# RWKV-7 scan, state steps: the product with the state as one 128x128 matmul, and the 128-row sums issued behind the 64x64 ones

**Profile.** How to read it: one execution, slowest core, us unless ns; L and a number is a source line. 1 busy time by engine, 2 the same in 40 slices (tenths; PEclk the granted TensorE clock), 3 DMA queues, 4 the chain that set the end, 5 groups by cost and what they waited for, 6 DMA issues and landing times.

```text
span 2417.6 us, 56027 instructions; the slowest of 8 cores (2398.5 to 2417.6 us)
## 1 busy us (share of the span) xinstructions
PE 2027.9 (84%) x21611; PEld 1145.6 (47%) x21611; DVE 1446.6 (60%) x3550; ACT 1236.6 (51%) x3109; POOL 826.6 (34%) x1534
## 2 busy tenths in 40 slices
PE   3887788787999978888999788777779999888898
PEld 2464444565544534444545444354445555544344
DVE  2565566556556666667665757656566555666632
ACT  2455455676655545555445544355555565555312
POOL 1332233442333323333443333332323333233332
PEclk9999799777899979999999989966669999899999
DMA  7369433992456474444666645422133443544585
GB/s 157 54 98 174 67 48 54 137 148 42 65 86 91 63 146 70 72 72 68 120 94 112 131 70 82 70 45 36 23 72 62 83 71 71 107 83 69 85 155 117
DMA packets 94828, 209.79 MB, mean 87 GB/s; under 512 B 40521, under 2 KB 42722, under 8 KB 94534
## 3 DMA queue, kind: packets, MB, share of 16 engines
q0 software_dynamic: 49744, 165.96, 44.6%
q1 hardware_dynamic: 44822, 40.26, 6.3%
HBM read 356.30 MB, written 15.82 MB: 154 GB/s over the span
## 4 chain that ended last, share of the span: by engine, by line
PE 61%; DVE 17%; ACT 12%; issue 7%; DMA 2%; POOL 2%; DVEq 0%; ACTq 0%; SPq 0%; POOLq 0%
PE ps L185 57%; PE ps L188 4%; ACT L191 3%; DVE s_dense L208 2%; DVE s_M L201 2%; ACT s_dense L191 2%; ACT s_XZY L194 1%; DVE s_xt L208 1%; DVE s_XZY L205 1%; DVE s_R L205 1%; DVE s_dense L217 1%; ACT s_xnb L191 1%; DVE s_SBK L205 1%; DMA s_R<-ck 1%; ACT s_rn L191 1%
## 5 line engine op out<-in xcount | busy, mean ns | idle before, releaser
L185 PE MATMUL ps<-s_xnT,s_ring 128*128 128x512 bf16 (+1 forms) x4384 | 943.2, 354 | 50.5 <-DVE s_dense L208 26.5
L185 PEld LDWEIGHTS ps<-s_xnT,s_ring 128*128 128x128 bf16 x4384 | 400.3, 103 | 300.0 <-issue 76.3
L224 POOL DMA_DIRECT2D s_ring<-wall x284 | 164.2, 579 | 667.5 <-PE ps L185 644.4
L194 ACT CAST s_XZY<-ps 128x256 bf16<-128x256 f32 (+2 forms) x816 | 256.9, 336 | 241.3 <-PE ps L185 238.0
L191 ACT ACT_TABLE_LOAD x153 | 196.3, 1283 | 178.8 <-PE ps L185 150.9
L205 DVE TENSOR_TENSOR s_XZY<-ps,s_XZY 128x128 bf16<-128x128 f32 (+1 forms) x672 | 175.1, 283 | 124.1 <-ACT s_XZY L194 93.4
L185 PE MATMUL ps<-s_XZY 64*64 64x64 bf16 (+1 forms) x4704 | 185.5, 211 | 53.6 <-DVE s_XZY L205 40.4
L191 ACT ACTIVATE s_dense<-ps 128x512 f32<-128x512 f32 (+1 forms) x208 | 120.4, 582 | 209.1 <-PE ps L185 201.5
L208 DVE SCALAR_TENSOR_TENSOR s_dense<-s_dense,ps 128x512 f32<-128x512 f32 (+2 forms) x176 | 116.2, 660 | 165.6 <-PE ps L185 88.3
L185 PEld LDWEIGHTS ps<-s_XZY 64*64 64x64 bf16 x4704 | 131.4, 111 | 175.7 <-DVE s_XZY L205 128.5
L214 DVE CAST s_U<-ps 64x128 bf16<-64x128 f32 x272 | 76.5, 283 | 117.4 <-PE ps L185 114.6
(11 more groups left out here) (248 smaller groups left out, 4347.7 us busy)
## 6 DMA issues: line engine op xcount, KB each, us to landing
s_ring<-wall POOLq DMA_DIRECT2D x284, 512.0 KB, 6.3
s_xt<-xall SPq DMA_DIRECT2D x34, 512.0 KB, 10.1
y<-s_xt SPq DMA_DIRECT2D x17, 512.0 KB, 3.6
s_R<-ck POOLq DMA_DIRECT2D x16, 512.0 KB, 9.2
s_R<-cv POOLq DMA_DIRECT2D x8, 512.0 KB, 10.6
s_dense<-cv POOLq DMA_DIRECT2D x8, 512.0 KB, 11.2
s_R<-swkv SPq DMA_DIRECT2D x16, 256.0 KB, 6.6
wkvs<-s_R SPq DMA_DIRECT2D x16, 256.0 KB, 4.8
```

Source lines behind the costliest of these rows:

```text
L185: return self.put(self.e.matmul(out, lhsT, rhs, start=start, stop=stop))
L194: return self.put(self.e.copy(out=out, in_=in_))
L224: return self.e.dma_start(out=out, in_=in_)
```

**Timings so far.**

| | before |
|---|---|
| median of 3 runs (lowest to highest) | 2498.06 us (2471.95 to 2504.52) |
| the profiled execution, time | 2418.63 us |
| its span, slowest core | 2417.6 us |
| mean granted TensorE clock of that core | 0.894 |
| busy: PE, DVE, ACT, POOL | 84%, 60%, 51%, 34% |
| chain that ended last: PE, DVE, ACT, issue | 61%, 17%, 12%, 7% |

**Task.**

```python
def _wkv_step(S, inp):
    r, w, k, v, kk, a = inp
    sa = jnp.einsum('bhvk,bhk->bhv', S, kk)
    S = (S * w[:, :, None, :] - sa[..., None] * (kk * a)[:, :, None, :]
         + v[..., None] * k[:, :, None, :])
    o = jnp.einsum('bhvk,bhk->bhv', S, r)
    return S, o
...
    seq = tuple(jnp.moveaxis(z, 1, 0) for z in (r, decay, k, v, kk, a))
    s_final, o = lax.scan(_wkv_step, wkv_state.astype(jnp.float32), seq)
```

**Modification.** In a step, `WT` of both half-chunks is now the stationary operand of one matmul that writes all 128 rows of `S0`; only the 64 rows of the present x are read. The other rows hold nothing that is used: the next `early` starts them anew. Since both halves of `WT` are read, the first step waits for the second ScalarE copy, `("wt", 1)`. In `early`, the two sums over 128 rows (x = 1) are issued last, behind those into `O`. `mm_open` is `mm` with the group check of the build turned off.

```diff
--- before.py
+++ after.py
@@ -183,6 +183,9 @@
 
     def mm(self, out, lhsT, rhs, start=True, stop=True):
         return self.put(self.e.matmul(out, lhsT, rhs, start=start, stop=stop))
+
+    def mm_open(self, out, lhsT, rhs, start, stop):
+        return self.put(self.e.matmul(out, lhsT, rhs, start=start, stop=stop, skip_group_check=True))
 
     def tr(self, out, in_, ident):
         return self.put(self.e.transpose(out, in_, ident))
@@ -980,6 +983,7 @@
         g, par, j = u.g, u.par, u.j
         AR, M0 = K.AR[par], K.M0[j % 2]
         S0, MB, O = ps[3], (ps[6], ps[5]), ps[7]
+        open_ = E.mm_open
         yield from scan_head(u)
         yield 11.45
 
@@ -987,33 +991,40 @@
 
             G, x = divmod(c, 2)
             cc = slice(c * 64, c * 64 + 64)
-            rows = slice(0, 64) if x == 0 else slice(0, 128)
             for h in range(2):
-                mm(S0[HS(x), G * 128 + 64 * h:G * 128 + 64 * h + 64], K.XZY[HS(x), 2 * h + G, 64:128], K.LV[HS(x), 2 * h + G, :], h == 0, False)
-            if c == 1:
-                E.wait_ge(S["act_sc"], (g, "wt", 1))
-            for h in range(2):
-                mm(MB[c % 2][HS(h), cc], K.tok[rows, G, 2, HS(h)], K.tok[rows, G, 3, HS(h)], True, False)
+                open_(S0[HS(x), G * 128 + 64 * h:G * 128 + 64 * h + 64], K.XZY[HS(x), 2 * h + G, 64:128], K.LV[HS(x), 2 * h + G, :], h == 0, False)
+            if x == 0:
+                early_m(c)
             if c > 0:
                 E.wait_ge(S["pe_sc"], (g, "O", c - 1))
             elif g >= 1:
                 E.wait_ge(S["dve_po"], (g - 1, "c"))
             for h in range(2):
                 mm(O[HS(h), cc], K.tok[HS(x), G, 3, HS(h)], K.SBK[HS(x), h, G, 192:256], True, False)
+            if x == 1:
+                early_m(c)
+
+        def early_m(c):
+
+            G, x = divmod(c, 2)
+            rows = slice(0, 64) if x == 0 else slice(0, 128)
+            for h in range(2):
+                mm(MB[c % 2][HS(h), c * 64:c * 64 + 64], K.tok[rows, G, 2, HS(h)], K.tok[rows, G, 3, HS(h)], True, False)
         E.wait_ge(S["act_sc"], (g, "lv"))
         early(0)
         for c in range(4):
             G, x = divmod(c, 2)
             cc = slice(c * 64, c * 64 + 64)
             yield chain_at(c)
-            E.wait_ge(S["act_sc"], (g, "wt", x))
+            if c == 0:
+                E.wait_ge(S["act_sc"], (g, "wt", 1))
             if c > 0:
                 E.wait_ge(S["dve_sc"], (g, "m0", c - 1))
             elif u.first:
                 E.wait_ge(S["act_sc"], (g, "m0"))
             else:
                 E.wait_ge(S["dve_sc"], (g - 1, "end"))
-            mm(S0[HS(x), G * 128:G * 128 + 128], K.WT[:, G, x, :], M0[:, :], False, True).then_inc(S["pe_sc"].up((g, "U", c)), 1)
+            open_(S0[:, G * 128:G * 128 + 128], K.WT[:, G, :, :].rearrange("p x t -> p (x t)"), M0[:, :], False, True).then_inc(S["pe_sc"].up((g, "U", c)), 1)
             mm(O[:, cc], M0[:, :], AR[:, 1, cc], False, False)
             rows = slice(0, 64) if x == 0 else slice(0, 128)
             yield chain_at(c) + 0.7
```

**Forecast.** TensorE was taken to bound the chunk steps: 68 us saved over 64 units, less 14 us for WT, leaves 54 us, 85% kept as 46 us. Predicted 2452 us, 2405 to 2495 us in 8 of 10 cases.

**Effect.** Change in run time: -0.42%.

| | before | after |
|---|---|---|
| median of 35 runs | 2420.55 us | 2411.1 us |
| ratio to before, 95% interval | | 0.9958 (0.9944 to 0.9972) |
| mean span of cores 4 to 7, profiled execution | 2406.5 us | 2399.2 us |

The kernel is 0.4% faster, about 10 us. The three runs of before known ahead of the prediction (median 2498.06 us) lay above what 35 runs give, 2420.55 us, because the chip has a state in which the cores of one die are granted a lower clock; the profiled execution of after has it too, on cores 0 to 3 (0.867 to 0.876, for 0.889 to 0.901 on cores 4 to 7). All readings of after are therefore from cores 4 to 7, and in the sums over a program those cores are used for every kernel.

A forecast was written before the change was run, and what follows sets the result against it.

The forecast's parts named there:

- The new order of the sums: Sums in the two steps with x = 1: one return to 64*64 less, saving 2 x 0.12 us per unit.
- The gain of the product's shape: Behind the product with the state: no change from 128*64 to 128*128, saving 4 x 0.125 us per unit.
- The rival: Gaps belong to dependences and the drain of the sums, not shape; only the later WT wait acts, 14 us, for 2512 us.
- the wait for U: Before the sums that use U: VectorE's work is done before the four 512-column matmuls end.
- The entry: Shape change ahead of the product, after the 512-column matmuls: removed in three steps of a unit, 3 x 0.11 us.
- A flat 15%: In some steps the product waits for VectorE's state, so 85% of the 54 us is taken as kept, 46 us.
- The WT wait: Product waits for the second WT copy: adds half of 0.43 us, 14 us over 64 units, all counted.
- exit: Shape change behind the product, before the 128*128 matmul: removed in four steps of a unit, 0.125 us each.

**Why the prediction was wrong.**

The main cause: half of the change made the kernel slower. The forecast was 46 us less (1.8%); it came to about 10 us (0.42%). The new order of the sums was counted as a saving of 15 us and cost 15 us: with the order alone in the kernel before, the time rose to 1.006 of it (1.0038 to 1.0081), and with the old order put back beside the new product it came out at 0.993 of before (0.9912 to 0.9948), for 0.9958 with the new one (0.9944 to 0.9972). In the traces that is 10.5 us.

**The gain of the product's shape was right, and so was its cause.** The forecast was that behind the product 0.125 us go each time TensorE changes from the 128*64 shape to 128*128, 32 us over 256 products. The start of the next matmul moved from 176 ns behind the product to 56 or 66 ns, and 31.6 us were saved there. The rival, that such gaps come from dependences and not from the shape, fell here. The Trainium skill ("TensorEngine Tiling (Array Packing)", Key Properties) says that changing the tiling mode drains TensorE; the trace agrees, with about 0.11 us for one change. Of the 31.6 us, some 7 us did not last beyond the same steps. The forecast had VectorE done before the four projection matmuls end, which puts the wait for U at nothing. Before the change TensorE stood idle for U in 203 of 1024 steps, 30.0 us per core, and after it in 228, 36.1 us. In such steps of chunks 1 to 3 the sums with U came only about 0.02 us sooner behind the product; in the others it was 0.12 to 0.13 us.

**The entry was half right.** 0.11 us at three products of a unit was to save 21 us; the traces show 10.4 us. Ahead of chunk 1's product the median fell from 0.967 to 0.874 us. Ahead of chunk 2's nothing was gained in sum (+1.0 us), and the median rose from 0.985 to 1.115 us: there TensorE is idle for VectorE's state in 168 of 256 steps before and in 177 after, 45.5 and 47.7 us per core. In the step looked at, VectorE began to form the state 0.86 us after its sum was begun, with other work ahead of it in its queue. A flat 15%, 8 us, had been taken off for such waits. The projection matmuls ended last in the step that was read, and chunk 2 was not looked at.

**The step that failed** is the term for the new order of the sums: one return to the 64*64 shape less in the two steps with x = 1, where `early` follows chunks 0 and 2: 2 x 0.12 us per unit, 15 us in all. It counted shape changes and passed over the wait that the diff shows in between: the sums into O of a chunk wait for the end of the previous chunk's sums into O. Where only 64*64 matmuls stand between, they start 0.27 us after the previous chunk's began in chunks 0 and 2 of the new order, and 0.28 us in chunk 1 of either (medians of cores 4 to 7). In the kernel before it is 0.286 us in chunks 0 and 2, with the 128-row sums and both their changes of shape in between, so these filled that wait and cost next to nothing; put behind, they cost 0.133 us in each of these steps, from 0.488 to 0.621 us. With all state-free sums into O issued ahead of the chain, so that nothing waits for them, the same stretch took 0.341 us, and 0.366 in place of 0.579 us in chunk 1, where the remaining matmuls change no shape. So it is the wait, and not the shape. (That kernel took 0.9888 of before, where 0.976 to 0.985 was expected: 17.7 of the 43.6 us won there went into the waits for VectorE's state ahead of the products of chunks 2 and 3.) The Trainium skill (the same page, Gotcha 1: PSUM Pressure) says that different row tiles can't access the same PSUM bank at once, and that the program has to order them. That would be the reason for the wait, since a chunk and the next are on rows 0:64 and 64:128 of the stationary data and add into one bank; no run here leaves the wait out while the order stays, so it is not shown.

**The WT wait was right in kind**: 14 us were forecast, 11.0 us were paid, 0.17 us per unit. With the old order of the sums, and the first chunk's product narrow again and waiting for the first WT copy alone, 10.9 us of it came back, but 7.1 us of exit went, and the sum over all stretches stayed within 0.3 us.

Added up: -31.6 and -10.4 for the product, +15.3 for the order and +11.0 for WT give -15.7 us; all else takes +8.3, and 7 us are left on the cores compared. Of those 8.3 us, 7.2 are between the product's successor and the sums with U, where the wait for U is. The same stretch is 9.2 to 14.3 us longer than before in the three further kernels with the wide product, and 0.1 us with the new order alone, so it comes with the product. The other 1.1 us were not isolated. Set against the forecast, the order is 30 us worse and WT 3 us better. The entry at 0.093 us would be worth 18 us and not 21; some 7 us of it, ahead of chunk 2's product, and 7 us of the exit went into waits for VectorE, for the 8 us that had been taken off.

The base was off too: 2452 us was counted from 2498 us, and the same kernel takes 2420.55 us in 35 runs. The measured 2411.1 us lies in the stated range for that reason, not for the sum's.

**What to carry to other kernels.**

Before a matmul is moved to save a change of shape, ask what it hides where it stands: if the next instruction waits for an earlier result anyway, the changes inside that wait are free, and the same matmuls put behind it are paid in full. A wider product that makes use of rows nobody reads can be worth it when its neighbours are 128*128, since both changes of shape go, at no more columns; check which operand it then waits for. And take such a saving step by step: where the next product waits for another engine's queue, as in chunk 2 here, an earlier start of what stands ahead of it was worth nothing, and where it waits for the result itself, as for U here, the gain behind the product is lost too.

**What the hardware showed that was not expected.**

- A change from 128*64 to 128*128 stationary shape costs time although both are over 128 rows: the matmul behind the product starts 176 ns after it with the change, and 56 to 66 ns without. From 64*64 to 128*128 it is 0.15 us from start to start behind a pair with 64 columns; what that pair itself takes was not measured apart.
- A wait of TensorE for its own earlier sums took 0.27 us (chunks 0 and 2 of the new order) and 0.28 us (chunk 1) from the start of the two 64-column matmuls to the start of what waited, in the median of 256 steps each on cores 4 to 7, while each record is 0.20 to 0.22 us long. In chunks 0 and 2 of the old order the 128-row sums fill 0.286 us, so the wait is not seen apart there.
- The widened product writes 128 rows and has records no longer than the narrow one's (243 for 258 ns in the mean on core 5).
